# Attention scores: a bias table for each chunk, a row maximum taken with the addition, and four products by a column

**Profile.** The page is one execution under the profiler, slowest core; times in us unless marked ns, Lnnn a source line. Parts: engine busy times, 40 slices in busy tenths (PEclk is TensorE's granted clock), DMA queues, the critical chain, the costliest instruction groups (busy, mean ns, idle before and its releaser), DMA issues.

```text
span 1952.6 us, 27565 instructions
## 1 busy us (share of the span) xinstructions
PE 1907.1 (98%) x10558; PEld 1713.0 (88%) x10558; DVE 1092.5 (56%) x1889; ACT 898.0 (46%) x1795; POOL 683.0 (35%) x604
## 2 busy tenths in 40 slices
PE   7989999999999999999999999999999999999997
PEld 5767887687989998899999989999997999999797
DVE  7965416755783417547843474694337459442834
ACT  6764435645563214445632354573225347431632
POOL 0136675876222123521311262222126222212531
PEclk9999999999999999999999999999999999999999
DMA  6667884377675773466767527776753676677355
GB/s 233 241 244 274 303 309 162 130 281 271 251 272 206 266 249 126 159 225 248 282 232 281 207 108 260 269 269 238 280 221 110 233 280 243 254 272 255 110 204 184
DMA packets 110483, 451.02 MB, mean 231 GB/s; under 512 B 14836, under 2 KB 55060, under 8 KB 66324
## 3 DMA queue, kind: packets, MB, share of 16 engines
q1 hardware_dynamic: 110352, 449.25, 63.9%
HBM read 362.69 MB, written 86.52 MB: 230 GB/s over the span
## 4 chain that ended last, share of the span: by engine, by line
PE 78%; DVE 11%; ACT 4%; DMA 3%; issue 2%; POOL 1%; SPq 0%; DVEq 0%; ACTq 0%; POOLq 0%
PE psum L1344 68%; PE psum L1439 3%; PE psum L1407 3%; PE psum L1422 2%; DVE conv_out L1034 2%; DMA w_stage<-w_big 1%; DMA w_split<-w_cache 1%; PE psum L1383 1%; DVE inv_rms L1003 1%; DVE lru_or_o L1067 1%; DVE scores L1133 1%; DVE resid L1103 1%; DVE gate_i L1051 1%; PE psum L1356 1%; DVE conv_out L1030 1%
## 5 line engine op out<-in xcount | busy, mean ns | idle before, releaser
L1344 PE MATMUL psum<-b_hi,w_split 128*128 128x384 f32 (+2 forms) x2880 | 810.4, 354 | 7.4 <-DMA w_split<-w_cache 2.2
L1344 PE MATMUL psum<-a_hi,w_split 128*128 128x384 f32 (+2 forms) x2560 | 723.3, 357 | 7.1 <-DVE a_lo L997 6.0
L1344 PEld LDWEIGHTS psum<-b_hi,w_split 128*128 128x128 f32 x2880 | 531.7, 189 | 61.0 <-issue 23.1
L1344 PEld LDWEIGHTS psum<-a_hi,w_split 128*128 128x128 f32 x2560 | 472.4, 189 | 40.9 <-issue 10.3
L1344 PE MATMUL psum<-b_lo,w_split 128*128 128x384 f32 (+2 forms) x1440 | 504.1, 350 | 0.0
L1344 PE MATMUL psum<-a_lo,w_split 128*128 128x384 f32 (+2 forms) x1280 | 447.9, 350 | 0.0
L610 POOL TENSOR_TENSOR square_sum<-square_sum,square 128x384 f32<-128x384 f32 (+2 forms) x139 | 154.5, 1111 | 422.6 <-ACT square L774 422.6
L1344 PEld LDWEIGHTS psum<-b_lo,w_split 128*128 128x128 f32 x1440 | 271.9, 189 | 11.6 <-issue 0.4
L1344 PEld LDWEIGHTS psum<-a_lo,w_split 128*128 128x128 f32 x1280 | 241.7, 189 | 18.1 <-issue 4.4
L620 POOL TENSOR_TENSOR gate_tanh<-gate_tanh,lru_or_o 128x384 f32<-128x384 f32 (+1 forms) x80 | 87.2, 1090 | 331.0 <-DVE gate_tanh L1086 324.6
L774 ACT ACTIVATE square<-resid 128x384 f32<-128x384 f32 (+2 forms) x140 | 77.4, 553 | 254.4 <-DVE resid L1259 167.8
(11 more groups left out here) (172 smaller groups left out, 2481.0 us busy)
## 6 DMA issues: line engine op xcount, KB each, us to landing
w_split<-w_cache SPq DMA_DIRECT2D x272, 1024.0 KB, 4.9
w_cache<-w_split SPq DMA_DIRECT2D x68, 1024.0 KB, 6.7
w_stage<-w_big SPq DMA_DIRECT2D x68, 512.0 KB, 5.5
w_split<-w_cache_small SPq DMA_DIRECT2D x64, 256.0 KB, 4.4
x_stage<-x SPq DMA_DIRECT2D x32, 192.0 KB, 5.6
resid<-x SPq DMA_DIRECT2D x4, 1536.0 KB, 10.2
y_out<-resid SPq DMA_DIRECT2D x3, 1536.0 KB, 10.3
w_cache_small<-w_split SPq DMA_DIRECT2D x16, 256.0 KB, 6.3
```

Of the source, the lines that this page charges most:

```text
L1344: ins = nc.tensor.matmul(bank(g, c), W[:, s, w, k, :], x[:, k, 0:tt], start=(k == 0 and n == 0), stop=(k == nk - 1 and n == 2))
```

**Starting point.**

- time, median of 3 runs: 1952.8 us (1951.04 to 1958.85)
- span of the profiled execution: 1952.6 us
- TensorE matmuls busy: 1907.1 us, 98%
- VectorE busy: 1092.5 us, 56%
- ScalarE busy: 898.0 us, 46%
- GpSimd busy: 683.0 us, 35%
- mean granted TensorE clock: 0.991

**Reference program.**

```python
def _sink_attention(q, k, v, dist, valid, sinks, slopes):
    s = jnp.einsum('...qkgd,...skd->...kgqs', q, k) * (HEAD_DIM ** -0.5)
    s = s - slopes[:, :, None, None] * dist
    s = jnp.where(valid, s, NEG_INF)
    sink_col = jnp.broadcast_to(sinks[:, :, None, None], s.shape[:-1] + (1,))
    p = jax.nn.softmax(jnp.concatenate([s, sink_col], axis=-1), axis=-1)[..., :-1]
    return jnp.einsum('...kgqs,...skd->...qkgd', p, v)
```

**Patch.** A table `bias` of 16 heads x 128 columns is written by ScalarE in each chunk, two heads behind each of the eight query tiles, as `-slope * dist`. It lies in the place of `square`, `square_sum` and `square_sum_in0`. For every unit except the first block of chunk 0, four operations add a head's table to its scores and also give that head's row maximum; a small operation turns the four maxima and the sinks into the negative maximum that the exponential takes. VectorE thus no longer reads the sink column of the scores, and ScalarE waits for it in VectorE's place. The division is four products, each of a head's 128 columns by its column of reciprocals, where it was one product of 512 columns by a broadcast operand.

```diff
--- before.py
+++ after.py
@@ -165,6 +165,11 @@
     return 4 * (2 * (tile // 4) + par) + tile % 4
 
 
+def unit_head(i):
+
+    return head_at(2 * (i // 4) + i % 2, i // 2 % 2)
+
+
 def slope(head):
     return 2.0 ** (-8.0 * (head + 1) / NH)
 
@@ -265,9 +270,13 @@
         TG = sb("gate_tanh", [3, T0])
         R = sb("inv_rms", [T0])
         RN = sb("inv_rms_in0", [T0])
+        bias_at = place[0]
         SQ = sb("square", [2, T0])
         ACC = sb("square_sum", [T0])
         ACCN = sb("square_sum_in0", [T0])
+
+        BIAS = sb_at("bias", [NH, BLK], F32, bias_at)
+        assert 4 * NH * BLK <= place[0] - bias_at
         DIST = sb("dist", [3, BLK])
         OLD = sb("from_before", [BLK])
         OLD_T = sb("from_before_t", [BLK])
@@ -291,6 +300,8 @@
         CSO = sb("conv_state_out", [KT, NSEQ, PREV])
         NM = sb("row_max_neg", [4, 4])
         DEN = sb("row_sum", [4, 4])
+        TOP = sb("row_max", [3, 4])
+        SNG = sb("sinks_neg", [NH])
         SP = sb_at("softplus_tmp", [6, KT], F32, t_at)
         assert place[0] <= nc.sbuf_usable_end, place[0]
 
@@ -406,6 +417,8 @@
 
         s_done = stage("s_done", events)
         s_read = stage("s_read", events)
+        dist_ready = stage("dist_ready")
+        bias_ready = stage("bias_ready", 1)
         nm_ready = stage("nm_ready", events)
         exp_done = stage("exp_done", events)
         p_ready = stage("p_ready", events)
@@ -834,6 +847,8 @@
             def exps(g, ev, s, sc, width):
 
                 act.wait_ge(nm_ready.sem, nm_ready.at(g, ev + 1))
+                if width == BLK:
+                    act.wait_ge(sink_set.sem, sink_set.at(g, ev - in_groups[g] + 1))
                 for i in range(4):
                     ins = nc.scalar.activation(sc[:, i, 0:width + 1], sc[:, i, 0:width + 1], ACT.Exp,
                                                bias=NM[:, s, i:i + 1], accum_out=DEN[:, s, i:i + 1])
@@ -957,6 +972,13 @@
                     if kind == "q":
                         act.wait_ge(proj_free.sem, proj_free.at(g, c + 1))
                         nc.scalar.activation(Ahi[:, m, 0:tp], Q[:, m, 0:tp], ACT.Copy).then_inc(q_hi.sem, 1)
+                    if kind == "q":
+                        if g == 0 and m == 0:
+                            act.wait_ge(dist_ready.sem, dist_ready.at(0, 1))
+                        for i in (2 * m, 2 * m + 1):
+                            ins = nc.scalar.activation(BIAS[:, i, :], DIST[:, 0, :], ACT.Copy, scale=-slope(unit_head(i)))
+                        if m == KT - 1:
+                            ins.then_inc(bias_ready.sem, 1)
                     if c in (Q1 + 1, Q1 + 2):
 
                         t, nb = c - Q1 - 1, blocks_of(g)
@@ -1117,21 +1139,29 @@
                 dve.wait_ge(s_done.sem, s_done.at(g, ev + 1))
                 if g or b:
                     link(v.copy_predicated(new, OLD[:].bitcast(U32).unsqueeze(1).to_broadcast([128, 4, BLK]), old))
-                for i in range(4):
-                    ins = v.scalar_tensor_tensor(sc[:, i, 0:BLK], DIST[:, 0 if g or b else 2, :],
-                                                 -slope(head_at(2 * quad + i % 2, i // 2)), new[:, i, :],
-                                                 ALU.mult, ALU.add)
-                ins.then_inc(s_read.sem, 1)
-                dve.wait_ge(s_read.sem, s_read.at(g, ev + 1))
-                dve.wait_ge(sink_set.sem, sink_set.at(g, u + 1))
-                row_max(1 + u % 3, sc, BLK)
+                if g or b:
+                    for i in range(4):
+                        ins = v.tensor_tensor_reduce(sc[:, i, 0:BLK], new[:, i, :], BIAS[:, 4 * quad + i, :], 1.0, -3e38,
+                                                     ALU.add, ALU.max, accum_out=TOP[:, u % 3, i:i + 1])
+                    ins.then_inc(s_read.sem, 1)
+                    dve.wait_ge(s_read.sem, s_read.at(g, ev + 1))
+                else:
+                    for i in range(4):
+                        ins = v.scalar_tensor_tensor(sc[:, i, 0:BLK], DIST[:, 2, :], -slope(unit_head(4 * quad + i)),
+                                                     new[:, i, :], ALU.mult, ALU.add)
+                    ins.then_inc(s_read.sem, 1)
+                    dve.wait_ge(s_read.sem, s_read.at(g, ev + 1))
+                    link(v.tensor_reduce(TOP[:, u % 3, :], sc[:, :, 0:BLK], AX_X, ALU.max))
+                v.scalar_tensor_tensor(NM[:, 1 + u % 3, :], TOP[:, u % 3, :], -1.0, SNG[:, 4 * quad:4 * quad + 4],
+                                       ALU.mult, ALU.min).then_inc(nm_ready.sem, 1)
 
             def divide(g, ev, s, sc, width):
 
                 dve.wait_ge(exp_done.sem, exp_done.at(g, ev + 1))
                 link(v.reciprocal(DEN[:, s, :], DEN[:, s, :]))
-                v.tensor_tensor(sc[:, :, 0:width], sc[:, :, 0:width],
-                                DEN[:, s, :].unsqueeze(2).to_broadcast([128, 4, width]), ALU.mult).then_inc(p_ready.sem, 1)
+                for i in range(4):
+                    ins = v.tensor_scalar(sc[:, i, 0:width], sc[:, i, 0:width], DEN[:, s, i:i + 1], None, ALU.mult)
+                ins.then_inc(p_ready.sem, 1)
 
             def attention(g):
                 nb, nu, whole = blocks_of(g), units_of(g), whole_of(g)
@@ -1151,6 +1181,7 @@
                 half_gate(g, G1, 0, R)
                 if seqs_of(g):
                     divide(g, 0, 0, SSC, SKEYS)
+                dve.wait_ge(bias_ready.sem, bias_ready.at(g, 1))
                 unit_scores(g, 0)
                 silu(g, KT)
                 unit_scores(g, 1)
@@ -1309,7 +1340,9 @@
                             ins.then_inc(q_ready.sem, 1)
                     if c == Q1 and g == 0:
                         v.tensor_scalar(OLD[:], DIST[:, 1, :], BLK, None, ALU.is_lt)
-                        v.tensor_tensor(DIST[:, 0, :], DIST[:, 1, :], DIST[:, 2, :], ALU.min)
+                        v.tensor_tensor(DIST[:, 0, :], DIST[:, 1, :], DIST[:, 2, :], ALU.min)\
+                         .then_inc(dist_ready.sem, 1)
+                        v.tensor_scalar(SNG[:], VEC[:, V_SINK:V_SINK + NH], -1.0, None, ALU.mult)
                         link(v.tensor_scalar(OLD_T[:], DIST[:, 2, :], BLK, None, ALU.is_lt))
                         link(v.scalar_tensor_tensor(OLD_T[:], DIST[:, 2, :], 0.0, OLD_T[:], ALU.is_gt, ALU.mult))
                     if c == G1 - 1:
```

**Outcome.** Change in run time: +0.57%.

The changed kernel takes 1965.04 us (median of 6 runs, 1961.35 to 1967.55); the kernel before takes 1953.37 us beside it. The ratio is 1.0057, with a 95% interval of 1.0046 to 1.0069: slower by about 12 us. The profiled execution has a span of 1965.2 us, 12.6 us over that of before.

A forecast was written before the change was run, and what follows sets the result against it. TensorE was taken to bound the attention stretches; at most 3.3 + 1.7 + 2.9 = 7.9 us of its waits could end earlier, about half expected, with nothing counted for ScalarE's table products. Forecast 1949 us, range 1944 to 1957.

The forecast's parts named there:

- four pieces by a column should take some 900 ns in all: In the division of a unit's scores on VectorE: four products together some 900 ns, against a median of 1294 ns for one.
- near 58 us: VectorE's work over 64 units: about 0.5 + 0.4 = 0.9 us less for each, from the maximum and the scaling.
- almost all off the path: In the attention stretches TensorE bounds the kernel, so almost all of VectorE's near 58 us saved would not shorten it.
- three of TensorE's waits: Scaled scores 3.3 us, biased scores 1.7 us, and 2.9 us without a traced releaser: at most 7.9 us can end earlier.
- half of those waits would go: Of TensorE's 7.9 us of waits that could end earlier, about half was expected to.
- Slack of over 20 us in a stretch: In chunk 1's and a later chunk's attention VectorE has 54.57 and 56.88 us of work, leaving more than 20 us slack.
- The table's products on ScalarE are free: 80 table products, some 0.25 us each, 20 us, counted as nothing because ScalarE waits 159.8 us for projected queries in that phase.
- The way to a slower kernel: Addition with maximum takes twice its time, four scalings queue behind GpSimd more often; 0.2 us per unit, 1966 us; slower 9%.

**Why the prediction was wrong.**

The forecast was 1949 us, within 1944 to 1957, with a time within 0.5% of before at 84%. The kernel takes 1965.04 us, slower by 0.57%. In what follows a unit is one block of 128 tokens and four heads; chunk 0 is the first of the five chunks of tokens, with 16 units.

The main cause: each of the four products by a column that make the division can have to wait for a GpSimd operation, and in chunk 0 up to three of a unit's four did, so that they took up to 4.87 us and TensorE waited for them. With one product put back in the changed kernel it took 1952.5 us, no different from before; with the four products alone put into the kernel before it took 1971.8 us; and with four products in a form that does not wait for GpSimd (each also writes out a row sum), all else as changed, 1951.8 us.

- **The step that failed: "four pieces by a column should take some 900 ns in all."** Four do take 0.88 us when GpSimd stands still. But over the kernel they took 108.9 us for 64 units, 1.70 us each, and up to 4.87 us, against 83.0 us, 1.30 us each, for the one product of before. The prediction had seen that one product took from 691 to 2872 ns and had guessed at GpSimd as the reason, and yet it priced the four by the undisturbed case. The price left out was a possible wait at each start: GpSimd's next operation can go ahead between two products, and so in the stall at 343 us the four products of one unit waited out a mask product, a gate product and a weight split in a row.
- **VectorE's work was to fall by "near 58 us", some 33 of them from the maximum and 25 from the scaling.** It went from 1092.5 to 1090.0 us. The maximum did go (44.2 us before; now 4 x 0.69 = 2.7 us and 12.6 us for the small operation), that is 28.9 us less. But the scaling took 108.9 - 83.0 = 25.9 us more. Reading out the 240 maxima, which had no term, has a group of 19.8 us, but a readout starts together with the next addition (both at 341.60 us, for one), so most of it adds nothing.
- **VectorE's gain was to be almost all off the path, with at most three of TensorE's waits, for the scaled scores, for the biased scores and one without a releaser, 7.9 us in all, to end earlier: right as a bound.** With one product put back and the rest of the change kept, VectorE's work was 1065.9 us instead of 1092.5, and the time stayed (ratio 0.9993, 0.9983 to 1.0002). That half of those waits would go was too much: they still came to 2.9 + 2.2 + 1.8 = 6.9 us. And the argument was used on one side only. Slack of over 20 us in a stretch did not take up a delay of 3 to 4 us at one spot: chunk 0 was the one stretch of the three shown where TensorE already stood idle for 6.3 us, in part for this very operation.
- **The table's products on ScalarE are free: right.** They took 19.8 us, 20 us estimated; nothing waited for them, and with them and one product there is no loss.
- **The way to a slower kernel** was named in half ("four scalings queue behind GpSimd more often than one"), at 1966 us, near the measured time, and given 9%. That the number fits is luck: it came from 0.2 us for each of 64 units in every chunk, and from an addition of twice its time; but the addition took 287 ns on average where it had taken 282. The loss lies in chunk 0: of the 12.6 us between the two profiled executions, 11.7 lie in that chunk's attention, where the GpSimd operations include weight splits of 2.3 to 2.8 us.
- **A term that was missing: TensorE's clock.** Of those 11.7 us only 11.3 - 6.3 = 5.0 are more idle time of TensorE. In the other 6.7 it is busy, but with a granted clock of 0.91 over the stretch, where it was 1.00: after waits of 2.8, 3.7 and 1.8 us for the scaled scores the next 5 or 6 us ran at 0.73, 0.63 and 0.72, that is, in part at the lower of its two levels, 1.2 GHz, and eight value products took 1.91 instead of 1.02 us. A fourth fall, 0.57 over the 4 us from 314 us, came ahead of the first of these stalls, behind a wait of 1.8 us for biased scores; the kernel before has that wait too (1.7 us), and its clock was 1.00 there. So not all of the 6.7 us is shown to come from the products.

**What to carry to other kernels.**

Where VectorE's operation on SBUF operands has a spread of durations (here 691 to 2872 ns for one shape), something else may hold it up (here a GpSimd operation), and each piece it is cut into can have to wait anew: do not price the pieces by the undisturbed one. A form that does not wait (here the one that also writes out a row sum, 349 ns at most) can be the faster one although it does more. And a saving on an engine with slack is worth at most the waits for it, while a loss at the one spot where TensorE waits counts in full, and here TensorE's clock fell behind such waits as well.

**What the runs showed of the hardware.**

- Two kinds of VectorE operation waited until a GpSimd operation ended: a product by a column (271 ns at best, 2390 at most) and a product of two SBUF operands (276 to 2461 ns). The product by a column that also writes out its row sum did not (340 to 349 ns), nor did the addition of a PSUM and an SBUF operand that also gives the maximum (285 to 292 ns).
- In the longest stalls VectorE and GpSimd took turns: a product that had waited ran, and GpSimd's next operation went ahead of a later product of the same four. Three of four waited, and products of 0.88 us together became 4.87 us in this way.
- TensorE's granted clock in chunk 0's attention was 1.00 in the kernel before and with four products that write out a row sum, 0.98 with one product put back, 0.95 with the four products alone, and 0.91 with the whole change. The longest wait for the scaled scores does not settle it: it was 4.1 us with the four products alone and 3.7 us with the whole change. With one product put back a wait of 2.1 us was followed by 6 us at 1.00, and the clock fell later (0.66 over 389 to 394 us), behind another wait of 1.7 us; the kernel before has a wait of 1.7 us at the same place, and its clock stayed at 1.00. What decides between these cases stays open.
